# Stick-breaking attention in pairs of key steps, with the projection work cut into quarters

## What was changed

The steps are taken in pairs (a, b). TensorE runs the scores of a and of b, the values of the pair before, four quarters of side units (four matmuls each), the sums of a, three quarters, the sums of b, and three quarters or one and a small unit. The sums of a step now come in the same visit as its scores; before they came in the next step. The half side unit ahead of the first scores is gone; the products of the sample row with its cached values move from the last two steps to a place behind the first tile of the branches. VectorE and ScalarE get a fixed order for a pair; the rows of the carry tile that hold the bias are written before the attention, and for the second group of heads after step 7. Cut to its core:

```diff
-STEP_SIDES = [[("vsg", 0), ("vsg", 1)], [("u", 0)], [("u", 1), ("a", 0)], [("a", 1), ("vsg_turn", 0)], [("gate", 0)],
-              [("gate", 1)], [("gate", 2), ("mix", 0)], [("gate", 3), ("mix", 1)], [("gate", 4)], [("gate", 5)], [("gate", 6)],
-              [("gate", 7)], [("gate", 8)], [("gate", 9), ("pool", 0)], [("gate", 10), ("pool", 1)], [("gate", 11)]]
-UNITS = [u for step in STEP_SIDES for u in step]
+SLOTS = [(4, 3, 3), (4, 3, 3), (4, 3, 1), (4, 3, 1), (4, 3, 3), (4, 3, 3), (4, 3, 1), (4, 3, 1)]
+LAST_UNIT = {1: ("vsg_turn", 0), 2: ("mix", 0), 3: ("mix", 1), 5: ("pool", 0), 6: ("pool", 1)}
+FULL_UNITS = [("vsg", 0), ("vsg", 1), ("u", 0), ("u", 1), ("a", 0), ("a", 1)] + [("gate", m) for m in range(12)]
+UNITS = []
+QUARTERS = []
+FINISHED = []
+for p, slots in enumerate(SLOTS):
+    QUARTERS.append([])
+    FINISHED.append([])
+    for count in slots:
+        first = sum(len(q) for pair in QUARTERS for q in pair)
+        QUARTERS[-1].append([(FULL_UNITS[q // 4], q % 4) for q in range(first, first + count)])
+        FINISHED[-1].append([unit for unit, part in QUARTERS[-1][-1] if part == 3])
+        UNITS += FINISHED[-1][-1]
+    if p in LAST_UNIT:
+        UNITS.append(LAST_UNIT[p])
...
+            def carry_high(i):
+
+                act.wait_ge(rows_zero, 2 * (i // NT) + 2)
+                A(carry[i % 2][0:1, :, :, :], carry_row[:, :, :, :], ACT.Copy).then_inc(carry_hi, 1)
...
+            for p in range(STEPS // 2):
+                a, b = 2 * p, 2 * p + 1
+                soft_abs(a)
+                soft_log(a)
+                soft_abs(b)
+                soft_high(a)
+                soft_log(b)
+                soft_high(b)
+                if p == 7:
+                    act.wait_ge(dec_arg, 1)
+                    A(a_dec[:, :, :], z_dec[:, :, :], ACT.Exp).then_inc(dec_exp, 1)
+                act.wait_ge(cum_ps, a + 1)
+                act.wait_ge(carry_raw, carried(b))
+                carry_high(b)
+                head_probs(a)
+                act.wait_ge(cum_ps, b + 1)
+                if (b + 1) % NT:
+                    act.wait_ge(carry_raw, carried(b + 1))
+                head_probs(b)
+                if (b + 1) % NT:
+                    carry_high(b + 1)
...
+            dve.wait_ge(bias_made, HEADS)
...
+            for i in range(2):
+                carry_rows(i)
...
+            def carry_raised(i):
+
+                dve.wait_ge(cum_ps, i)
+                V.tensor_tensor(flat(carry_row[:, :, :, :]), scores(i - 1)[0:1], flat(zb[(i - 1) % 3][0:1, :, :, :]), ALU.subtract
+                                ).then_inc(carry_raw, 1)
+
+            def carry_low(i):
+
+                dve.wait_ge(carry_hi, carried(i))
+                V.tensor_tensor(carry[i % 2][32:33, :, :, :], carry_row[:, :, :, :], carry[i % 2][0:1, :, :, :].bitcast(F32),
+                                ALU.subtract).then_inc(carry_lo, 1)
...
+            for p in range(STEPS // 2):
+                a, b = 2 * p, 2 * p + 1
+                biased(a)
+                if p:
+                    units_out(FINISHED[p - 1][2])
+                    if p - 1 in LAST_UNIT:
+                        units_out([LAST_UNIT[p - 1]])
+                if p == 7:
+                    dve.wait_ge(dec_cum, 1)
+                    V.tensor_tensor(z_dec[:, :, :].rearrange("p g h -> p (g h)"), bank(4)[:, 0:NPG * HEADS],
+                                    z_dec[:, :, :].rearrange("p g h -> p (g h)"), ALU.add).then_inc(dec_arg, 1)
+                biased(b)
+                if a % NT:
+                    carry_low(a)
+                softplus(a)
+                soft_low(a)
+                late = QUARTERS[p][0][-1]
+                early = [u for u in FINISHED[p][0] if (u, 3) != late]
+                units_out(early)
+                softplus(b)
+                carry_raised(b)
+                soft_low(b)
+                carry_low(b)
+                units_out(FINISHED[p][0][len(early):] + FINISHED[p][1])
+                if p in (1, 2):
+                    cached_product(p - 1)
+                if p == 4:
+                    cached_scores(0)
+                if p == 5:
+                    cached_scores(1)
                     dve.wait_ge(dec_z, NPG)
                     V.tensor_tensor(z_dec[:, :, :], z_dec[:, :, :], bias_h[:, :].unsqueeze(1).to_broadcast([P, NPG, HEADS]),
                                     ALU.add).then_inc(dec_z, 1)
-                if i == DEC_SP:
+                if p == 6:
                     dve.wait_ge(dec_l, 1)
                     V.scalar_tensor_tensor(sp_dec[:, :, :], z_dec[:, :, :], 0.0, t_dec[:, :, :], ALU.max, ALU.add).then_inc(dec_sp, 1)
-                if i == DEC_ARG:
-                    dve.wait_ge(dec_cum, 1)
-                    V.tensor_tensor(z_dec[:, :, :].rearrange("p g h -> p (g h)"), bank(4)[:, 0:NPG * HEADS],
-                                    z_dec[:, :, :].rearrange("p g h -> p (g h)"), ALU.add).then_inc(dec_arg, 1)
-
-                if j:
-                    dve.wait_ge(cum_ps, i)
-                    V.tensor_tensor(flat(carry_row[:, :, :, :]), scores(i - 1)[0:1], flat(zb[(i - 1) % 3][0:1, :, :, :]), ALU.subtract
-                                    ).then_inc(carry_raw, 1)
-                if j < 2:
-                    if g:
-                        dve.wait_ge(cum_ps, i - 1)
-                    dve.wait_ge(bias_made, HEADS)
-                    V.memset(carry[i % 2][0:DH, :, :, :].bitcast(F32), 0.0).then_inc(rows_zero, 1)
-                    V.tensor_copy(carry[i % 2][DH:P, :, :, :], bias_t[DH:P, g, :, :, :]).then_inc(bias_hi, 1)
-                    dve.wait_ge(bias_hi, 2 * g + j + 1)
-                    V.tensor_tensor(carry[i % 2][96:P, :, :, :], bias_t[96:P, g, :, :, :], carry[i % 2][96:P, :, :, :].bitcast(F32),
-                                    ALU.subtract).then_inc(bias_lo, 1)
-                s = soft[i % 2][:, :, :, :]
-                dve.wait_ge(ln1_made, i + 1)
-                V.scalar_tensor_tensor(s, zb[i % 3][:, :, :, :], 0.0, s, ALU.max, ALU.add).then_inc(sp_made, 1)
-                if j:
-                    dve.wait_ge(carry_hi, carried(i))
-                    V.tensor_tensor(carry[i % 2][32:33, :, :, :], carry_row[:, :, :, :], carry[i % 2][0:1, :, :, :].bitcast(F32),
-                                    ALU.subtract).then_inc(carry_lo, 1)
-                if len(SIDES[i]) > 1 and not two_full(i):
-                    side_out(SIDES[i][0])
-                if i >= 2:
-                    dve.wait_ge(cum_ps, i - 1)
-                dve.wait_ge(sphi_made, i + 1)
-                V.tensor_tensor(soft_lo[i % 2][:, :, :, :], s, soft_hi[i % 2][:, :, :, :].bitcast(F32), ALU.subtract).then_inc(splo_made, 1)
-            side_out(SIDES[STEPS - 1][-1])
-            dve.wait_ge(dec_av, 2)
+                if b + 1 == NT:
+                    carry_rows(NT)
+                    carry_rows(NT + 1)
+                elif b + 1 < STEPS:
+                    carry_raised(b + 1)
+            units_out(FINISHED[-1][2])
+            dve.wait_ge(dec_av, 1)
...
+            def side_quarter(unit, part):
+
+                n = UNITS.index(unit)
...
+                t = columns(tiles(b, 2, width)[:, i, :], panel(w, KT), ct, h, cols, ks=range(half * KT // 2, (half + 1) * KT // 2))
+                if part == 3:
+                    t.then_inc(side_ps, 1)
...
-            side(SIDES[0][0], (0,))
             pe.wait_ge(q_made, 2)
-            for i in range(STEPS):
-                head_scores(i)
-                if i >= 2:
-                    head_values(i - 2)
-
-                if i == 0:
-                    side(SIDES[i][0], (1,))
-                elif two_full(i):
-                    side(SIDES[i][0])
-                else:
-                    side(SIDES[i][0], (0,))
-                if i:
-                    head_sums(i - 1)
-                if not two_full(i):
-                    side(SIDES[i][0], (1,))
-                if len(SIDES[i]) > 1:
-                    side(SIDES[i][1])
-                if i == DEC_CUM:
+            for p in range(STEPS // 2):
+                a, b = 2 * p, 2 * p + 1
+                head_scores(a)
+                head_scores(b)
+                if p:
+                    head_values(a - 2)
+                    head_values(b - 2)
+                for unit, part in QUARTERS[p][0]:
+                    side_quarter(unit, part)
+                head_sums(a)
+                for unit, part in QUARTERS[p][1]:
+                    side_quarter(unit, part)
+                head_sums(b)
+                for unit, part in QUARTERS[p][2]:
+                    side_quarter(unit, part)
+                if p in LAST_UNIT:
+                    side_small(LAST_UNIT[p])
...
-                if DEC_AV <= i < DEC_AV + 2:
...
-            head_sums(STEPS - 1)
...
                     head_values(STEPS - 1)
+                    pe.wait_ge(dec_exp, 1)
...
+                    for pr in range(PAIRS):
+                        for page in range(NPG):
```

(169 more changed lines are left out.)

## What the kernel has to compute

```
z = q @ k.T * scale + bias                     # per head, keys strictly before the query
log_rest = where(mask, log_sigmoid(-z), 0)
after = reverse_cumsum(log_rest) - log_rest    # over the keys
a = where(mask, exp(log_sigmoid(z) + after), 0)
out = a @ v
```

## The kernel as it stood

| what | us |
|---|---|
| time, median of 3 runs (lowest, highest) | 385.12 (384.62, 386.3) |
| time of the profiled execution | 383.39 |
| span of its slowest core | 381.7 |
| TensorE busy in the span | 370.7 (97%) |
| VectorE, ScalarE busy in the span | 200.4 (52%), 132.7 (35%) |
| attention, 110 to 219 us of the span: TensorE busy | 106.05 of 109 |
| attention: VectorE, ScalarE busy | 73.88, 60.83 |

### Its profile

The page is one execution under the profiler, slowest core; times in us unless marked ns, Lnnn a source line. Parts: engine busy times, 40 slices in busy tenths (PEclk is TensorE's granted clock), DMA queues, the critical chain, the costliest instruction groups (busy, mean ns, idle before and its releaser), DMA issues.

```text
span 381.7 us, 6894 instructions; the slowest of 8 cores (380.3 to 381.7 us)
## 1 busy us (share of the span) xinstructions
PE 370.7 (97%) x2884; PEld 344.4 (90%) x2884; DVE 200.4 (52%) x444; ACT 132.7 (35%) x246; POOL 48.9 (13%) x88
## 2 busy tenths in 40 slices
PE   8999999999999999999999999999999999999993
PEld 7888888888898998988899999999999999999993
DVE  2895559910127568787757434344676555530003
ACT  4860031121224355655665630221543322330001
POOL 3543120000230000033500000013000000000000
PEclk9999999999999999999999999999999999999997
DMA  6999410480285229979976478885988895659701
GB/s 181 319 288 323 119 58 27 127 313 2 99 264 137 115 82 287 339 33 202 327 283 219 110 254 285 295 295 203 278 311 280 287 313 203 240 218 300 286 2 55
DMA packets 11871, 79.77 MB, mean 209 GB/s; under 512 B 2640, under 2 KB 3792, under 8 KB 7360
## 3 DMA queue, kind: packets, MB, share of 16 engines
q1 hardware_dynamic: 7632, 74.73, 61.4%
q10 hardware_dynamic: 3440, 2.58, 2.7%
q0 software_dynamic: 768, 2.02, 2.0%
HBM read 78.09 MB, written 1.24 MB: 208 GB/s over the span
## 4 chain that ended last, share of the span: by engine, by line
PE 91%; DVE 3%; ACT 2%; DMA 2%; issue 1%; ACTq 0%; DVEq 0%
PE ps L1016 22%; PE ps L1234 20%; PE ps L942 12%; PE ps L997 12%; PE ps L1250 10%; PE ps L1202 4%; PE ps L1082 3%; PE ps L1110 2%; PE ps L1100 2%; DMA x_raw<-x_keys 2%; PE ps L1208 1%; DVE carry_row L782 1%; PE ps L1095 1%; ACT zb L547 1%; DVE soft_lo L805 1%
## 5 line engine op out<-in xcount | busy, mean ns | idle before, releaser
L1016 PE MATMUL ps<-h,ring 128*128 128x131 f32 (+2 forms) x640 | 79.9, 279 | 0.4 <-issue 0.4
L1016 PEld LDWEIGHTS ps<-h,ring 128*128 128x128 f32 x640 | 75.3, 189 | 3.5 <-issue 3.0
L1234 PE MATMUL ps<-h,ring 128*128 128x131 f32 x672 | 75.9, 275 | 0.0
L1234 PEld LDWEIGHTS ps<-h,ring 128*128 128x128 f32 x672 | 75.8, 190 | 0.0
L1250 PE MATMUL ps<-g_t,ring 128*128 128x129 f32 x352 | 39.5, 274 | 0.0
L1250 PEld LDWEIGHTS ps<-g_t,ring 128*128 128x128 f32 x352 | 39.4, 191 | 0.0
L623 ACT ACTIVATE conv<-up_x,conv_p 128x131 f32<-128x131 f32 x44 | 19.4, 489 | 44.3 <-DVE up_x L893 44.3
L903 DVE SCALAR_TENSOR_TENSOR conv<-up_x,conv_p,conv 128x131 f32<-128x131 f32 x88 | 27.4, 353 | 13.8 <-ACT conv L623 13.1
L997 PE MATMUL ps<-w_lo,x_hi 128*128 128x512 f32 x64 | 25.3, 396 | 0.0
L997 PE MATMUL ps<-w_hi,x_hi 128*128 128x512 f32 x64 | 25.3, 395 | 0.0
L997 PE MATMUL ps<-w_hi,x_lo 128*128 128x512 f32 x64 | 25.3, 395 | 0.0
(11 more groups left out here) (201 smaller groups left out, 551.4 us busy)
## 6 DMA issues: line engine op xcount, KB each, us to landing
ring<-w_in SPq DMA_DIRECT2D x11, 2048.0 KB, 14.9
ring<-w_up SPq DMA_DIRECT2D x11, 2048.0 KB, 10.1
ring<-w_dn SPq DMA_DIRECT2D x8, 1408.0 KB, 7.7
ring<-w_br SPq DMA_DIRECT2D x3, 2048.0 KB, 11.5
ring<-w_out SPq DMA_DIRECT2D x2, 2048.0 KB, 10.9
x_raw<-x_keys SPq DMA_DIRECT2D x7, 513.5 KB, 7.6
ring<-w_key SPq DMA_DIRECT2D x8, 256.0 KB, 8.1
x_str<-x_keys ACTq DMA_DIRECT2D x1, 524.0 KB, 7.4
```

The lines of the kernel that those rows point to most:

```text
L1016: t = M(out, w[:, k, ct * P:(ct + 1) * P], x[:, k, cols], start=(k == 0), stop=(k == count - 1))
L1234: t = M(tiles(UP_BANKS[n % 4], 2, NQ)[:, i, :], panel(p, KT)[:, k, (2 * (n % 2) + i) * P:(2 * (n % 2) + i + 1) * P], h2[:, k, :], start=(k ...
```

## Expected

TensorE was taken to bound the attention; some 5 us saved in waits, values and scores, against new stalls of 2.5 us, left a net gain of 2.5 us: 382.6 us, range 379 to 387.5.

## Measured

The kernel now needs 0.71% more time.

The changed kernel takes 388.78 us (median of 20 executions), the kernel before 385.1 (also of 20); the ratio is 1.0071 with a 95% interval of 1.0051 to 1.0091. It is slower by 0.7%, where 382.6 us was predicted.

A forecast was written before the change was run, and what follows sets the result against it.

The forecast's parts named there:

- The scores' wait for the exponential: TensorE in the attention: scores wait for the exponential that frees their bank, 2.1 us in five waits, to be saved.
- two smaller waits: Two other TensorE waits in the attention, some 0.8 us, to be saved.
- One visit for two steps: Two steps' values take 1.04 us, not 1.18; eight pairs save about 1.1 us, and an estimated as much in scores.
- Seven passes: Between a step's scores and sums in one visit: 4.7 us, with handovers about 5.2, just covered by TensorE's 5.3 us.
- the path between the two sums: Second step's passes and the carry's three short ones need about 4.1 us; TensorE's work there covers about 4.2.
- the copy of the queries: At the start, the lost half side unit no longer hides copying the queries, costing about 0.6 us.
- All new stalls: Total of the new stalls the change brings, taken at 2.5 us.
- the net gain: Whole kernel: some 5 us saved, new stalls at 2.5 us, so 2.5 us gained, giving 382.6 us.
- the chains that the prediction looked at: Scores to sums, about 5.2 us under 5.3 of cover, and between the two sums, about 4.1 under about 4.2.
- VectorE has something else in the way: Small stalls come wherever VectorE also has the cached product or the new bias rows at the change of head groups.
- TensorE's own idle time and switches: In the attention, only TensorE's idle time and its switches between kinds of product can be saved.
- The strongest way to the other side: Both chains miss cover in every pair by 0.5 us each: about 10 us stalls against 5 saved, 390 us; slower: 0.15.

## Looking back

### Why the prediction was wrong

The measured outcome, 0.7% slower, has one main cause: a stop of the DMA transfers that now starves TensorE inside the attention. GpSimd stores 4 KB and 62 KB of small runs there. Before the change the two stores went out 11.0 us apart, and each stop passed while TensorE had its weights. The pairs bring them within 1.8 us of each other and ask for three weight panels 5 us later (142.3 us instead of 137.2). On the slowest core of the profiled execution a panel then needs 31.3 us to land, TensorE waits 5.7 us for it, and runs the next three quarters of a side unit at a granted clock of 0.50 (1.2 GHz), in 5.58 us instead of 2.69. That is 5.7 + 2.9 = 8.6 us. On the seven other cores the stop holds up TensorE's instructions, and TensorE waits 1.5 to 5.8 us in all.

Three edits show how far this goes. With both stores left out, the stop is gone and no core waits in a side unit. With the second store alone put back one step, two executions have one wait of 0.5 us on one core between them. With the column tiles of the pooling input moved ahead, so that two of the panels are asked for 11.7 us earlier, no core waits either; but that shortened the stop as well, so whether the late request is needed beside the stores is not shown.

The account closes. From the row sums of the values to the first product of the output projection one core of the kernel before took 138.98 us (98.43 to 237.41 us), the slowest core of the changed kernel 144.09 (100.39 to 244.48). With the second store alone put back one step, a core at full clock took 136.00. So the pairs gain 2.98 us and the collision costs 8.09; the 8.6 above, less the 0.3 by which the other waits differ (1.3 + 0.6 in the changed kernel, 0.9 + 0.7 + 0.6 with the store put back), is 8.3, within 0.2 of it. What the metric takes is the slowest of eight cores: in the same profiled execution core 4 waits only some 1.5 us in the side units, keeps its clock, and needs 380.3 us.

Point by point:

- The scores' wait for the exponential was to go, with two smaller waits, about 2.9 us. Right: on the core of 138.98 us these were 2.8 + 0.4 us, and no core of the changed kernel shows either.
- One visit for two steps was to save 0.14 us in values, and as an estimate as much in scores. Right, and a little small for the scores: 1.09 us instead of 2 × 0.65, so 0.21. It was counted for eight pairs; the last pair's values shared a visit before the change too, so seven gain.
- Seven passes of 4.7 us, with handovers 5.2, were to just fit under 5.3 us of TensorE's work, and the path between the two sums too. The passes are 4.86 us by their means in the kernel before, as the pass for the second part alone takes 0.85. Still right in nearly all pairs: with the store put back alone, three waits for VectorE's results are left in the whole attention, 1.6 us together, all between 155 and 170 us, around the change of head groups.
- The start was to lose 0.6 us for the copy of the queries. Right: 0.6 us.
- All new stalls were put at 2.5 us, the net gain at 2.5 us. For the chains that the prediction looked at this holds: 2.2 us of stalls, 2.98 us of gain.
- New stalls were to come only where VectorE has something else in the way; TensorE's own idle time and switches were all that counted. This is the step that failed. It treated the passes between the scores and the sums as all that TensorE waits for. The weight panels, the instructions and the two stores were not in the sum, though the diff moves both stores and panels: the second store from step 8 to step 7, and the last of the pooling input's tiles, whose end frees the buffers of three panels, into the third pair. It put them at nothing; the runs showed 8.6 us on the slowest core, 5.7 of waiting and 2.9 of lost clock. The page of the kernel before had a sign of it, its 18th slice (162 to 172 us):

```profile
DMA  6999410480285229979976478885988895659701
GB/s 181 319 288 323 119 58 27 127 313 2 99 264 137 115 82 287 339 33 202 327 283 219 110 254 285 295 295 203 278 311 280 287 313 203 240 218 300 286 2 55
```

The DMA row stands at 7 tenths there, and the slice moved 33 GB/s, a tenth of the slice ahead of it. The prediction did not take it up.

- The strongest way to the other side, chains that miss their cover in every pair, did not come about; the time it named, 390 us, was close to 388.78 for another reason.

The Trainium skill, "DMA: Bandwidth & Descriptors", section "Specifications", puts the smallest transfer for full rate at 512 B and says that below it the engine reads, modifies and writes; the runs of these stores, 8 and 124 bytes as they lie in SBUF, are below; in the trace they go as packets of 256 and 3968 bytes, and whether run or packet counts here no run shows. What the runs show is the loads beside them: about 300 GB/s through the stretch without the stores, 0 to 50 GB/s for 10 us with them. What the DMA engines do inside in that time no run here shows. The same page, section "Back-pressure in remote DMA", says: "Stalled writes stall the source SDMA engine's other queues too." Here the stores go to HBM and not to another core, and they come on another queue than the weights; the loads on the weights' queue stopped all the same, which fits the sentence but does not prove that it is the way. On the slowest core of the changed kernel the loads hang from 157.8 us on, while the first packet of that core's own store runs at 160.9; so the packets of its own store did not begin it.

A whole time below 385.1 us for an edited kernel was not measured: the gain of the pairs without the collision is shown in the attention and, with the second store put back, in the spans of the four cores that kept their clock (377.2 to 378.2 us against 380.1 to 383.1), not in the slowest of eight.

### What to carry to other kernels

When a change reorders work on one engine, list what its semaphores release besides the next computation: buffers for prefetched weights, and stores that wait for a step. Look for slices of the profile in which the DMA row is high and the GB/s fall to a tenth of their neighbours; find the store ahead of them, and keep it away from the time in which a panel must land. A kernel that prefetches with a margin of some microseconds can lose that margin to a change that is right about the computation.

### What the runs showed of the hardware

- Stores of 4 KB, one from each of the eight cores, in 128 × 4 runs of 8 bytes, were enough to bring the loads of a core from about 300 GB/s to 0 to 33 for 5 us: with the second store put back one step, the stop of a core went from 159 to 164 us, and the second store was issued only at 163.2. Without the two stores there is no stop.
- In the packets of the trace it is the loads that hang, not the store. On the slowest core of the changed kernel a 16 KB packet of weights takes 0.7 us as a median from 100 to 150 us, and up to 11.4 us from 157.8 on; without the stores none on the same core takes more than 2 us in the attention. The packets of the 4 KB store take 0.04 us each.
- The fetch of TensorE's instructions is held up by the same stop: on core 0 of the changed kernel no packet of the queue that brings instructions in 16 KB pieces stands between 151 and 177 us, where the same core of the kernel before has two, from 162.2 and 175.2. TensorE waits 4.9 us and goes on 1.4 us after the packet of 177.3 has landed.
- A wait of 5.7 us in the middle of TensorE's work cost a further 2.9 us by the granted clock, which fell to 0.50 during the wait. After shorter waits it went either way: behind waits of 2.0 and 2.4 us two cores ran 3.4 us at 0.50, and a core with a wait of 2.3 us kept 1.00 in the attention.
